# Interleaving one expert's combination with the stages of the next, and routing by pieces behind the output projection, in a hybrid attention/SSM/MoE block

### Which function is being tuned?

```python
h = rmsnorm(x, g_norm_mix)
proj = h @ w_in
q, k, v, u = jnp.split(proj, [D_ATTN, D_ATTN + D_KV, D_ATTN + 2 * D_KV], axis=-1)
attn = sliding_window_attention(q, k, v, attn_sinks, rel_bias_table)
ssm = s5_mixer(u, ...)
mixed = jnp.concatenate([rmsnorm(attn, g_attn_out), rmsnorm(ssm, g_ssm_out)], axis=-1)
x = x + mixed @ w_out
x = x + hierarchical_moe(rmsnorm(x, g_norm_ffn), ...)
out = rmsnorm(x, g_final)
...
def hierarchical_moe(h, w_router_group, b_router_group, w_router_expert, b_router_expert,
                     w_gate, w_up, w_down):
    t = h.reshape(bsz * seq, d)
    g_probs = jax.nn.softmax((t @ w_router_group).astype(f32) + b_router_group.astype(f32), axis=-1)
    g_idx = jnp.argmax(g_probs, axis=-1)
    ...
    top_vals, top_idx = lax.top_k(e_sel, TOP_K)
    top_w = jax.nn.softmax(top_vals, axis=-1) * g_gate
    ...
    for g in range(N_EXPERT_GROUPS):
        gate = jnp.einsum('td,edf->tef', t, w_gate[g])
        up = jnp.einsum('td,edf->tef', t, w_up[g])
        wgt = (expert_w * group_mask[:, g:g + 1])[..., None]
        hid = (jax.nn.silu(gate) * up).astype(f32) * wgt
        out = out + jnp.einsum('tef,efd->td', hid.astype(t.dtype), w_down[g],
                               preferred_element_type=f32)
```

### What does the change do?

In the expert loop, the combination of expert e-1 is issued in two halves (one per token block) before and after the transposes of expert e. It takes the down projection's rows as two float32r parts, y_hi (copied by ScalarE) and y_lo (the difference, by VectorE), with a float32r one-hot `place`. The norm's reciprocal and the routing weight are applied as per-row scales in silu and product, so that the mask is gone and the hidden rows are copied by ScalarE. Ahead of the loop, x1 is transposed and the router's partial logits are accumulated one piece behind the output projection; x1 itself, without its norm, is split into high and low parts by piece. The gather is done for the first 128 slots, then the first expert's gate and up are issued, then the gather of the other 384 slots. The first expert's weights are requested in parts while the output projection still runs. The last norm is done in pieces, and the attention bias and the router's weights are loaded on ScalarE's queue, earlier.

```diff
+            def piece_of(e, k):
+                chunks = 2 if k >= DOWN_A else 8
+                sp.dma_start(slot3(ring_of(k), chunks), expert_source(k, e)).then_inc(landed[ring_of(k)], 16)
+
+            def fetch(e, block_no):
                 for k in range(RING):
-                    if first:
-                        if k == 0:
-                            sp.wait_ge(consumed, NPRE)
-                    else:
-                        sp.wait_ge(consumed, NPRE + RING * (block_no - 1) + k + 1)
-                    chunks = 2 if k >= DOWN_A else 8
-                    sp.dma_start(slot3(ring_of(k), chunks), expert_source(k, e)).then_inc(landed[ring_of(k)], 16)
-
-            fetch(0, 0, first=True)
+                    sp.wait_ge(consumed, NPRE + RING * (block_no - 1) + k + 1)
+                    piece_of(e, k)
+
+            sp.wait_ge(w_lo_ready, 2 * N_OUT)
+            piece_of(0, DOWN_A)
+            piece_of(0, DOWN_B)
+            sp.wait_ge(consumed, NPRE - 1)
+            piece_of(0, GATE_A)
+            piece_of(0, UP_A)
+            sp.wait_ge(consumed, NPRE)
+            piece_of(0, GATE_B)
+            piece_of(0, UP_B)
...
-                q4 = lambda m: m.rearrange("p b (q c) -> p b q c", c=DC)[:, :, :, 4 * k:4 * k + 4]
-                pool.wait_ge(hi_ready, TB)
-                pool.tensor_tensor(q4(h2_lo), q4(h2), q4(h2_hi), ALU.subtract).then_inc(lo_ready, 1)
...
+            def silu(block_no, col):
+                sc.wait_ge(consumed, RING * block_no + (NPRE + 4))
+                nc_s.activation(gated_h[64:128, :], psum[0:64, 0, :], ACT.Silu, scale=col).then_inc(silu_ready, 1)
+
+            def hidden_and_rows(block_no):
+                sc.wait_ge(hidT_mm, block_no + 1)
+                nc_s.copy(hid[:, :, :], psum[:, 1, :].rearrange("p (m t) -> p m t", m=4)[:, :, P - CAP:P]).then_inc(hid_ready, 1)
+                sc.wait_ge(consumed, RING * block_no + (NPRE + 6))
+                for h in range(2):
+                    nc_s.copy(y_hi[:, h, :], psum[:, 2 + h, :]).then_inc(y_hi_ready, 1)
+
+            sc.wait_ge(scales_out, 1)
+            sc.wait_ge(zeroed, 2)
+            silu(0, row_scales[0:64, 0, 0:1])
+            for c in range(DC):
+                sc.wait_ge(gather_mm, DC + c + 1)
+                nc_s.activation(h_sorted[:, c, EARLY:SLOTS], psum[:, LATE_BANKS[c % 4], 0:SLOTS - EARLY], ACT.Copy, scale=g_ffn[:, c:c + 1]).then_inc(gather_act, 1)
             sc.dma_start(g_fin[:, :], a["g_final"].partition_broadcast(P)).then_inc(gfin_in, 16)
-
-            def expert(block_no):
-                sc.wait_ge(consumed, RING * block_no + (NPRE + 4))
-                nc_s.activation(gated_h[64:128, :], psum[0:64, 0, :], ACT.Silu).then_inc(silu_ready, 1)
-                sc.wait_ge(consumed, RING * block_no + (NPRE + 6))
-                nc_s.copy(y_rows[:, 0, :], psum[:, 2, :]).then_inc(y_copied, 1)
-
-            with sc.Fori(0, NE) as e:
-                expert(e)
+            hidden_and_rows(0)
+            scale_at = row_scales.rearrange("p m n -> p (m n)")
+            with sc.Fori(1, NE) as e:
+                silu(e, scale_at[0:64, bass.ds(e, 1)])
+                hidden_and_rows(e)
...
+            def x1_rest(k):
+                cols = slice(256 * k, 256 * (k + 1))
+                v.wait_ge(x1_hi_ready, k + 1)
+                TT(x1_lo[:, :, cols], x1[:, :, cols], x1_hi[:, :, cols], ALU.subtract).then_inc(x1_lo_ready, 1)
...
+            for cols in (slice(0, EARLY), slice(EARLY, SLOTS)):
+                for b in range(TB):
+                    link(TS(sel[:, b, cols], iota_s[:, cols], slot_t[:, 0, b:b + 1], None, ALU.is_equal))
+                for b in range(TB):
+                    STT(sel_r[:, b, cols], iota_s[:, cols], slot_t[:, 1, b:b + 1], sel[:, b, cols], ALU.is_equal, ALU.add).then_inc(sel_ready, 1)
...
+            ones_kb = one32_both.rearrange("p k b e -> p (k b) e")
+            TT(expert_scales[:, :, 0:NE].rearrange("p (k b) e -> p k b e", k=2), one32_both[:, :, :, :],
+               bcast(bcast(stat[:, 22:24], 1, 2), 3, NE), ALU.mult).then_inc(scales_ready, 1)
+            TT(expert_scales[:, :, NE:2 * NE], ones_kb, bcast(w_top.rearrange("p k b -> p (k b)"), 2, NE), ALU.mult).then_inc(scales_ready, 1)
+            v.wait_ge(scales_mm, 1)
+            nv.tensor_copy(row_scales[:, 0, :], psum[:, 2, 0:2 * NE]).then_inc(scales_out, 1)
...
-            def expert(block_no, base, limit, row):
-
-                TS(place[:, :], slot_row[:, 0, :], row, None, ALU.is_equal).then_inc(place_ready, 1)
-                v.wait_ge(place_ready, 2 * block_no + 1)
-                STT(place[:, :], slot_row[:, 1, :], row, place[:, :], ALU.is_equal, ALU.add).then_inc(place_ready, 1)
-                STT(wmask[:, :], iota_c[:, :], limit, wrow[:, bass.ds(base, CAP)], ALU.is_lt, ALU.mult).then_inc(mask_ready, 1)
+            scale_at = row_scales.rearrange("p m n -> p (m n)")
+
+            def gate(block_no, col):
                 v.wait_ge(silu_ready, block_no + 1)
-                TT(gated_h[64:128, :], psum[64:128, 0, :], gated_h[64:128, :], ALU.mult).then_inc(gated, 1)
-                v.wait_ge(hidT_mm, block_no + 1)
-                v.wait_ge(mask_ready, block_no + 1)
-                TT(hid[:, :, :], psum[:, 1, :].rearrange("p (m t) -> p m t", m=4)[:, :, P - CAP:P], bcast(wmask[:, :], 1, 4),
-                   ALU.mult).then_inc(hid_ready, 1)
-                v.wait_ge(consumed, RING * block_no + (NPRE + 6))
-                nv.tensor_copy(y_rows[:, 1, :], psum[:, 3, :]).then_inc(y_copied2, 1)
+                STT(gated_h[64:128, :], psum[64:128, 0, :], col, gated_h[64:128, :], ALU.mult, ALU.mult).then_inc(gated, 1)
+
+            def add_rows(block_no):
                 for b in range(TB):
                     for n in range(4):
                         v.wait_ge(comb_mm, 8 * block_no + (4 * b + n + 1))
                         xs = x1[:, b, 512 * n:512 * n + 512]
                         TT(xs, psum[:, 4 + n, :], xs, ALU.add).then_inc(summed, 1)
 
-            with v.Fori(0, NE) as e:
-                base = v.value_load(base_i[0:1, bass.ds(e, 1)], min_val=0, max_val=SLOTS)
-                expert(e, base, counts[:, bass.ds(e, 1)], row_of[:, bass.ds(e, 1)])
+            def places_and_rows(block_no, row):
+                TS(place_a[:, :], slot_row[:, 0, :], row, None, ALU.is_equal).then_inc(place_a_ready, 1)
+                v.wait_ge(place_a_ready, block_no + 1)
+                STT(place[:, :], slot_row[:, 1, :], row, place_a[:, :], ALU.is_equal, ALU.add).then_inc(place_ready, 1)
+                for h in range(2):
+                    v.wait_ge(y_hi_ready, 2 * block_no + (h + 1))
+                    TT(y_lo[:, h, :], psum[:, 2 + h, :], y_hi[:, h, :], ALU.subtract).then_inc(y_lo_ready, 1)
+
+            v.nop().then_inc(summed, 8)
+            gate(0, row_scales[64:128, 0, NE:NE + 1])
+            v.wait_ge(gather_mm, 2 * DC)
+            places_and_rows(0, row_of[:, 0:1])
+            with v.Fori(1, NE) as e:
+                gate(e, scale_at[64:128, bass.ds(e + NE, 1)])
+                add_rows(e - 1)
+                places_and_rows(e, row_of[:, bass.ds(e, 1)])
             nx = v.value_load(nx_i[0:1, :], min_val=0, max_val=XMAX - 1)
             with v.If(nx > 0):
                 with v.Fori(0, nx) as j:
-                    base = v.value_load(xbase_i[0:1, bass.ds(j, 1)], min_val=0, max_val=SLOTS)
-                    expert(j + NE, base, xlim[:, bass.ds(j, 1)], row_of_x[:, bass.ds(j, 1)])
+                    col = v.value_load(xcol_i[0:1, bass.ds(j, 1)], min_val=0, max_val=2 * NE * XM - NE - 1)
+                    gate(j + NE, scale_at[64:128, bass.ds(col + NE, 1)])
+                    add_rows(j + (NE - 1))
+                    places_and_rows(j + NE, row_of_x[:, bass.ds(j, 1)])
+            add_rows(nx + (NE - 1))
...
+            def columns(n):
+                pe.wait_ge(x1_out, n + 1)
+                if n >= 1:
+                    pe.wait_ge(x1T_act, n)
+                    pe.wait_ge(x1T_dve, n)
+                for c in range(2):
+                    for b in range(TB):
+                        last = tr(psum[:, 4 + c, P * b:P * b + P], x1[:, b, 256 * n + P * c:256 * n + P * c + P], ident[:, :])
+                last.then_inc(x1_t, 1)
+
+            def router(n):
+                pe.wait_ge(x1T_act, n + 1)
+                pe.wait_ge(x1T_dve, n + 1)
+                for c in range(2):
+                    for b in range(TB):
+                        last = mm(psum[:, 6 + b, 0:36], x1T[:, n % 2, c, P * b:P * b + P], wr[:, 2 * n + c, :],
+                                  start=(n == c == 0), stop=(n == N_OUT - 1 and c == 1))
+                last.then_inc(router_mm, 1)
+
+            pe.wait_ge(wr_ready, 1)
             for n in range(N_OUT):
                 pe.wait_ge(w_lo_ready, 2 * n + 2)
                 if n >= 2:
...
                     pe.wait_ge(mix_lo_ready, 6)
                 for b in range(TB):
```

(166 more changed lines are left out.)

256 lines of the change are left out of this document (137 added, 119 removed).

### What did one profiled run look like?

One profiled execution on the slowest core, in us unless ns is written; L12 is line 12 of the kernel. 1 busy time (PEld: TensorE's weight loads), 2 busy tenths in 40 slices (PEclk: granted clock), 3 DMA queues, 4 the chain that ended last, 5 costly groups with the idle time before them and its releaser, 6 DMA issues.

```text
span 1485.9 us, 16210 instructions
## 1 busy us (share of the span) xinstructions
PE 1293.4 (87%) x6156; PEld 675.1 (45%) x6156; DVE 560.5 (38%) x1044; ACT 248.1 (17%) x415; POOL 83.1 (6%) x82
## 2 busy tenths in 40 slices
PE   6699978789995899898998899988998989989895
PEld 5598956779994433233332233233333333333332
DVE  5999758056437132223222232222322223222323
ACT  2033144454322200001000000001000010000101
POOL 4030000000002000000000000000000000000000
PEclk9799669599995999999999999999999999999998
DMA  9843103037434599999999999999999999999991
GB/s 234 206 131 114 57 1 114 1 126 230 162 147 194 244 427 403 428 406 408 423 386 427 408 407 408 402 409 427 408 403 406 407 409 427 384 426 408 409 424 64
DMA packets 69548, 457.03 MB, mean 308 GB/s; under 512 B 5308, under 2 KB 40157, under 8 KB 44045
## 3 DMA queue, kind: packets, MB, share of 16 engines
q1 hardware_dynamic: 65680, 448.80, 73.8%
q0 software_dynamic: 1280, 5.24, 2.2%
q10 hardware_dynamic: 2556, 2.55, 0.5%
HBM read 451.34 MB, written 5.24 MB: 307 GB/s over the span
## 4 chain that ended last, share of the span: by engine, by line
PE 82%; DVE 8%; ACT 5%; DMA 3%; issue 2%; SPq 0%; POOL 0%; DVEq 0%; POOLq 0%; ACTq 0%
PE psum L1443 29%; PE psum L1457 18%; PE psum L1468 10%; PE psum L1204 7%; DMA ring_mem<-in_w_in 3%; PE psum L1365 2%; PE psum L1367 2%; PE psum L1366 2%; PE psum L1450 2%; DVE arena L1130 2%; DVE ssm_params L1136 2%; ACT arena L575 1%; ACT arena L684 1%; PE psum L1249 1%; PE psum L1415 1%
## 5 line engine op out<-in xcount | busy, mean ns | idle before, releaser
L1443 PE MATMUL psum<-ring_mem,arena 128*64 128x512 f32 x1024 | 446.3, 594 | 1.5 <-POOL arena L473 1.5
L1444 PE MATMUL psum<-ring_mem,arena 128*64 128x512 f32 x1024 | 446.3, 594 | 0.0
L1457 PE MATMUL psum<-ring_mem,arena 128*64 128x512 f32 x1024 | 261.9, 671 | 19.1 <-DVE arena L1133 19.1
L1443 PEld LDWEIGHTS psum<-ring_mem,arena 128*64 128x64 f32 x1024 | 137.6, 137 | 298.6 <-issue 298.6
L1468 PE MATMUL psum<-ssm_params,arena 64*128 64x512 f32 x512 | 154.1, 628 | 31.4 <-DVE ssm_params L1136 31.4
L1141 DVE TENSOR_TENSOR arena<-psum,arena 128x512 f32<-128x512 f32 x256 | 155.9, 680 | 44.8 <-PE psum L1468 44.8
L1130 DVE TENSOR_TENSOR arena<-psum,arena 64x512 f32<-64x512 f32 x32 | 22.2, 694 | 396.6 <-ACT arena L684 396.6
L1457 PEld LDWEIGHTS psum<-ring_mem,arena 128*64 128x64 f32 x1024 | 81.2, 152 | 177.8 <-issue 177.8
L1204 PE MATMUL psum<-arena,ring_mem 128*128 128x256 f32 x544 | 125.6, 395 | 15.6 <-DMA ring_mem<-in_w_in 14.9
L1444 PEld LDWEIGHTS psum<-ring_mem,arena 128*64 128x64 f32 x1024 | 137.6, 137 | 0.0
L1136 DVE COPY ssm_params<-psum 128x512 f32<-128x512 f32 x32 | 22.1, 691 | 267.7 <-PE psum L1457 267.7
(11 more groups left out here) (347 smaller groups left out, 1138.9 us busy)
## 6 DMA issues: line engine op xcount, KB each, us to landing
ring_mem<-in_w_gate SPq DMA_DIRECT2D x64, 2048.0 KB, 8.9
ring_mem<-in_w_up SPq DMA_DIRECT2D x64, 2048.0 KB, 13.2
ring_mem<-in_w_down SPq DMA_DIRECT2D x64, 2048.0 KB, 13.5
ring_mem<-in_w_in SPq DMA_DIRECT2D x9, 2048.0 KB, 8.6
ring_mem<-in_w_out SPq DMA_DIRECT2D x8, 2048.0 KB, 8.8
arena<-in_x SPq DMA_DIRECT2D x4, 1024.0 KB, 8.9
ring_mem<-in_w_glu SPq DMA_DIRECT2D x2, 2048.0 KB, 8.4
bias_skew<-ring_mem POOLq DMA_DIRECT2D x1, 3072.0 KB, 34.9
```

What stands on the lines that cost most here:

```text
L1443: g = mm(psum[0:64, 0, :], hs[:, 8 * half + c, :], wg[:, c, :], start=st, stop=sp_)
L1444: u = mm(psum[64:128, 0, :], hs[:, 8 * half + c, :], wu[:, c, :], start=st, stop=sp_)
L1457: last = mm(psum[64 * (n % 2):64 * (n % 2) + 64, 2 + n // 2, :], hid[:, 2 * half + c, :], w[:, c, 512 * n:512 * n + 512], start=(half == 0 ...
```

### What were the times without the change?

| what | us |
|---|---|
| median of 3 runs | 1478.79 (1466.27 to 1488.11) |
| the profiled execution, span | 1485.9 |
| PE busy | 1293.4 (87%) |
| DVE busy | 560.5 (38%) |
| ACT busy | 248.1 (17%) |
| POOL busy | 83.1 (6%) |
| L1443, gate (L1444, up, beside it) | 446.3 |
| L1457, down | 261.9 |
| L1468, combination | 154.1 |
| L1204, input projection | 125.6 |

### Faster or slower?

| | before | changed |
|---|---|---|
| median of 4 runs, us | 1477.99 (1466.27 to 1488.11) | 1429.79 (1413.34 to 1438.58) |
| profiled execution, span, us | 1485.9 | 1434.7 |
| PE busy | 1293.4 (87%) | 1269.3 (88%) |
| silu to silu, mean of 30 experts (second to last) | 30.67 | 29.23 |

The account below looks back on a forecast made before the run. TensorE's chain and the weight stream stood almost level, the stream binding after the change; loop 32, lead-in 20 and end 5 us gave 57 off the profiled 1485.9, the median lying 7 lower: 1422 us, range 1396 to 1450.

Parts of the forecast that it names:

- the lead-in: Ahead of the expert loop, from the output projection's end: earlier first gate, prefetched and refetched slots; net 20 us gained.
- the end: Behind the expert loop: the last combination and the norm in pieces give 5 us more.
- the change of the bound: Expert loop: TensorE's chain falls from 29.55 to about 26.5 us per expert; transfers then bind at about 29.3 us.
- The gain of the loop: Expert loop: 32 experts gain 1 us each, 32 us in all, not 32 x 3.
- The choice of experts: Routing ahead of the loop, slowed beside GpSimd's split: should lose about 8 us of its time.
- The rounding in two parts: Combination in the expert loop: sixteen rounded matmuls cost 4 to 4.8 us together.
- The way to a slower kernel: Expert loop: TensorE waits for weights, clock falls to 0.50, 2 us more per expert, about 1530 us; chance of slower 0.03.

### Why was the prediction right?

It said that the loop would turn from a closed TensorE chain of 29.55 us per expert (each step waits for the one before it, and TensorE has nothing else to do), over 30 with clock dips, into one bound by the weight stream at about 29.3 us; that the lead-in would give 20 us and the end 5; 57 us in all, hence 1422 us (1396 to 1450). The median came to 1429.79 us, 48.2 below the 1477.99 before; between the profiled executions it was 51.2. The mechanism of the loop was right. The terms of the sum were not: the loop gave 49 us instead of 32, the lead-in 2 instead of 20, the end next to nothing instead of 5. That the total came so near is luck, since these errors nearly cancel.

The main cause is the interleaving. With one expert's combination between the stages of the next, TensorE's chain per expert drops from 29.55 to 25.8 us, under the 29.3 us that the stream needs for 12.58 MB at 429 GB/s. With the interleaving alone undone the kernel took 1527.89 us, 3.5% over the kernel before. With a sixth of the bytes left out, the changed kernel became 71.3 us faster behind the output projection (998.4 to 927.1) and went to 26.9 us per expert; the kernel before, with the same cut, did not move (1054.2 and 1054.1). That is the change of the bound, from both sides.

- The change of the bound, from TensorE's chain to the stream: right, and near in number. Predicted 29.3 us per expert, measured 29.23 (30 intervals, the faster first ones included); predicted chain without the stream 26.5, measured 25.8. The stream ran at 427 to 430 GB/s through the loop. The Trainium skill, in "DMA: Bandwidth & Descriptors", section "Where 436 GB/s comes from", puts the ceiling of the fabric at 435 GB/s and lets the memory side, at about 358 GB/s per core, bind transfers into SBUF. The first figure agrees with the 427 to 430 here; the second does not hold for this core, which streamed alone at 429.
- The gain of the loop: mis-sized. The prediction had 1 us per expert, 32 in all. From the end of the first down projection to the last silu it was 49.0: 43.2 are 30 intervals that went from 30.67 to 29.23, and 5.8 are the first combination and its copies, which moved behind the next gate. The average before had been put at 30.3 us, for which no row was named; it was 30.67, as 20 of 31 experts took 31.2. A chain without slack loses every dip of the clock (1.6 us); one with 3.5 us of slack in front of the stream gives it back in the next expert (31.1, then 27.7).
- The lead-in, from the end of the output projection to the first down projection: this step failed. Its pieces were right. The projection grew by 8.8 us (10 predicted, from 96.8 to 105.6). The first gate started 32.8 us behind it (33 predicted, 61.1 before). Between the first gate's end and its down projection the late gather and the small matmuls behind it added 18.6 us (18 predicted); the first matmuls of that gate and of that down ran at a lower clock and added 3.0. But these pieces leave nothing: 28 us of an earlier gate, less 10, less 18. The 20 us were to come from slots fetched ahead and fetched again during the late gather, and no row was given for it. Measured were 2.1 us: the first down projection ended at 514.6 instead of 516.65, and the output projection had started 4.1 us earlier. The stream can't run past its six slots: it had filled the four gate and up slots again by about 500 us and then stood nearly still (share 0.01 from 504 to 511) until the down slots came free. The slots fetched again did serve the second and the third expert, whose steps took 25.8 and 27.2 us instead of 29.4; these 5.8 us are counted with the loop above, and with them the lead-in still gave 7.9 and not 20. With all requests of the first expert put back behind the projection nothing was lost (996.2 against 998.4 us). With the gather in one piece, the first gate started 3.7 us later, but the first down projection ended 9.2 us earlier, and from the projection to the end the kernel took 9.2 us less. From the end of the first down projection to the end of the kernel, the changed kernel and these two variants took 918.6 to 920.1 us. In these three the end of the first down projection counts, and not the start of the first gate.
- The choice of experts lost about 8 us, as predicted: TensorE waited 13.5 us for it before and 5.8 after. Before, four small VectorE operations took 2.0 to 2.2 us each (453.86 to 463.02) beside a GpSimd subtraction (453.71, 9.20 us); in the changed kernel GpSimd is idle there and they take 0.16 to 0.24. A reduction with one input among them (456.10) took 0.17. The Trainium skill, in "SBUF — State Buffer", section "Who interferes with whom", tells of a port pair that VectorE and GpSimd hold in turn; the trace agrees.
- The end: 5 us predicted, 0.1 gained. The last expert has nobody to hide its combination behind. From its silu to the end it took 29.4 us before, with a dip of 1.7 in down, and 29.3 after; the norm in pieces gave 1.3 (10.9 to 9.6 us behind the last addition), and the other half of the previous combination and the two copies of the rows took it back.
- The rounding in two parts, for which 4 to 4.8 us were allowed, took about 3.7; as plain float32, interleaved in the same way, the kernel was as fast (996.1 against 998.4 us behind the projection). It has no part in the gain.
- The way to a slower kernel, a clock that falls in the waits for weights, came to pass in part and cost the stream nothing. The waits were up to 2.7 us, and behind one of them the granted clock was 0.57 (956 to 960 us); 11 of the 31 intervals were 31 us long instead of 29.4. The slack absorbed it, and over 100 us the clock was 0.93 to 0.98 (0.95 to 0.98 before). The price named for it doesn't follow from its terms: 2 us in 32 experts are 64 on top of 1479, so 1543 us and not 1530.

What stays open: why the output projection started 4.1 us earlier (the bias and router loads were moved there, and the clock of that part varies between executions), and the 9.2 us of the whole gather as a share of the run time, since the medians don't separate the two kernels.

### What carries over to other kernels?

Where a tight compute chain and a nearly full weight stream stand side by side, compute the stream's time per step at its full rate first: it caps the gain. What the shorter chain leaves as slack is worth more than the difference of the undisturbed times (here 29.55 less 29.3 us, against 1.4 us measured per expert), since it absorbs the clock's dips. For a lead-in, don't ask when the first stage can start, but when the last slot that the stream waits for comes free; starting early and then stalling in the middle gains nothing there. The same cut of the bytes in the kernel before and after shows which bound holds in each.

### What did the runs show of the hardware?

- TensorE's granted clock dips for some microseconds inside experts whose waits are short, and the longest wait doesn't tell how much is lost. In the kernel before, the waits of an expert were at most 1.4 us, and 20 of 31 experts lost 1.6 us (clock 0.62 from 936.5 to 941 us). In the changed kernel a wait of 2.7 us stood ahead of the dip, and such experts lost 1.7 us (31.1 against 29.4; clock 0.57 from 956 to 960 us). With the interleaving undone, the longest wait was 2.0 us, and every second expert lost 4.0 us (30.4 and 34.4 in turn; clock 0.52 from 712 to 717 us). What sets the size of a dip is not shown.
- What stands ahead of the output projection runs at different paces from one execution to the next, though its code is the same in all variants of the changed kernel. The projection ended near 415 us with a granted clock of 0.91 from 100 to 300 us (three variants), at 425 us with 0.83 (one), and at 433 and 436 us with 0.80 (two). Each variant was profiled once; that this is also most of the spread of 25 us between executions of one kernel is likely from these sizes, but not shown.
